# Four attention variants: masks and biases added to the logits by identity matmuls instead of by VectorE

### What does this kernel compute?

```python
def causal_block_attention(q, k, v, scale, log_f_cum=None):  # mla; fox with log_f_cum
    ...
        s = jnp.einsum('bqhd,bkhd->bhqk', q_blk, k).astype(jnp.float32) * scale
        if log_f_cum is not None:
            s = s + (args[2].transpose(0, 2, 1)[..., None] - cum_keys)
        ...
        causal = key_pos[None, :] <= qpos[:, None]
        s = jnp.where(causal, s, -jnp.inf)
        p = jax.nn.softmax(s, axis=-1).astype(v.dtype)
        return jnp.einsum('bhqk,bkhd->bqhd', p, v)

def sliding_window_attention(q, k, v, sinks, scale):          # swa, window of 128 keys
    ...
    mask = (kpos >= 0) & (kpos <= qpos) & (qpos - kpos < SWA_WINDOW)
    s = jnp.where(mask[None, :, None, None], s, -jnp.inf)
    ...
    p = jax.nn.softmax(jnp.concatenate([s, sink], axis=-1), axis=-1)[..., :-1]
    o = jnp.einsum('bnkgqj,bnjkd->bnqkgd', p.astype(v.dtype), vb)

def dsa_attention(q, k, v, q_idx, k_idx, w_idx, top_k, scale): # dsa, top_k = 128
    ...
        score = jnp.where(key_pos[None, None, :] <= qpos[None, :, None], score, -jnp.inf)
        _, idx = lax.top_k(score, top_k)
        ...
        s = jnp.einsum('bqhd,bqkhd->bqhk', q_blk, k_sel).astype(jnp.float32) * scale
        ...
        p = jax.nn.softmax(s, axis=-1).astype(v.dtype)
```

### What does the change do?

For every head the mask or bias is now added by TensorE: after the logits' product an identity matmul accumulates into the same bank. That is the mask table over the last 128 columns (mla, the first blocks of swa and dsa), over 256 (later blocks of swa), the table of kept keys over all n columns (later blocks of dsa), and for fox the cumulative forget gates over all n columns, then the mask that was there before. VectorE's pass becomes a plain minimum over the bank, which it no longer writes. The logits of dsa now wait on TensorE for the table of kept keys. The tables "causal" and "upto" are 896 columns wide instead of 512, and "hidden" (512) is gone. A semaphore that only VectorE incremented is gone too.

```diff
--- before.py
+++ after.py
@@ -69,7 +69,7 @@
 TAB2 = {}
 _n = 0
 for _name, _w in [("cos64", 512), ("sin64", 512), ("cos32", 512), ("sin32", 512), ("rot64", 128), ("rot32", 128),
-                  ("causal", 512), ("hide", 256), ("hidden", 512), ("upto", 512)]:
+                  ("causal", 896), ("hide", 256), ("upto", 896)]:
     TAB2[_name] = (_n, _n + _w)
     _n += _w
 NTAB2 = _n
@@ -419,7 +419,7 @@
         P = [PB[:, i, :] for i in range(8)]
 
         slab_loaded = [sem(f"slab_loaded{s}") for s in range(2 * RING)]
-        at_pe, at_dve, at_act, pe_steps, dve_steps = (sem(n) for n in ("at_pe", "at_dve", "at_act", "pe_steps", "dve_steps"))
+        at_pe, at_dve, at_act, pe_steps = (sem(n) for n in ("at_pe", "at_dve", "at_act", "pe_steps"))
         rk_pe, rk_dve, rk_act, rk_pool = (sem(n) for n in ("rk_pe", "rk_dve", "rk_act", "rk_pool"))
         kv_staged, kv_stored, k_loaded, v_loaded, g_loaded = (sem(n) for n in ("kv_staged", "kv_stored", "k_loaded", "v_loaded", "g_loaded"))
         ex_filled, ex_drained, ex_drained_act = (sem(n) for n in ("ex_filled", "ex_drained", "ex_drained_act"))
@@ -1806,7 +1806,7 @@
 
                     out = at_ready(l, "fg", h, after=[("dve", "lf", 2)])
                     for j in range(4):
-                        m = mm(out[:, 128 * j:NX], lf[:, j, h:h + 1].to_broadcast([128, 128]), tab2("upto")[:, 0:512 - 128 * j], j, 4)
+                        m = mm(out[:, 128 * j:NX], lf[:, j, h:h + 1].to_broadcast([128, 128]), tab2("upto")[:, 384:896 - 128 * j], j, 4)
                     m.then_inc(at_pe, ak.one("fg", h))
 
                 def logits(u, pair):
@@ -1814,17 +1814,22 @@
                     v, i = ATTENTION[u]
                     k0, k1 = span(v, i)
                     n = k1 - k0
-                    outs = [at_ready(l, "L", u, h) for h in pair]
-                    parts = len(factors(v, 0))
-                    for part in range(parts):
+                    outs = []
+                    for h in pair:
+                        outs.append(at_ready(l, "L", u, h, after=[("dve", "keep", i)] * (v == "dsa" and i > 0)))
+                    for part in range(len(factors(v, 0))):
                         for out, h in zip(outs, pair):
                             q, key = factors(v, h)[part]
-                            m = pe.matmul(out[:, 0:n], q[rows_of(h), 128 * i:128 * i + 128], key[rows_of(h), k0:k1], start=(part == 0), stop=(part == parts - 1 and v != "fox"))
-                            if part == parts - 1 and v != "fox":
-                                m.then_inc(at_pe, ak.one("L", u, h))
-                    if v == "fox":
-                        for out, h in zip(outs, pair):
-                            pe.matmul(out[:, n - 128:n], ident, tab2("hidden")[:, 384:512], start=False, stop=True).then_inc(at_pe, ak.one("L", u, h))
+                            pe.matmul(out[:, 0:n], q[rows_of(h), 128 * i:128 * i + 128], key[rows_of(h), k0:k1], start=(part == 0), stop=False)
+                    for out, h in zip(outs, pair):
+                        if v == "dsa" and i > 0:
+                            m = pe.matmul(out[:, 0:n], ident, ranks[i], start=False, stop=True)
+                        else:
+                            if v == "fox":
+                                pe.matmul(out[:, 0:n], ident, cumk[:, h, 0:n], start=False, stop=False)
+                            hidden = min(n, 256) if v == "swa" else 128
+                            m = pe.matmul(out[:, n - hidden:n], ident, tab2("hide")[:, 256 - hidden:256], start=False, stop=True)
+                        m.then_inc(at_pe, ak.one("L", u, h))
 
                 def turned(u, h):
 
@@ -3234,18 +3239,7 @@
                     n = span(va, i)[1] - span(va, i)[0]
                     low = lows[u % 2][:, h:h + 1]
                     v.wait_ge(*at_done("pe", l, "L", u, h))
-                    if va == "fox":
-                        v.wait_ge(*at_done("act", l, "fg", h))
-                        added = cumk[:, h, 0:n]
-                    elif va == "dsa" and i > 0:
-                        added = ranks[i]
-                    elif va == "swa" and i > 0:
-                        added = tab2("hide")
-                    else:
-                        added = tab2("hidden")[:, 512 - n:512]
-                    bank = at_bank("L", u, h)[:, 0:n]
-                    v.sem_inc(dve_steps)
-                    m = v.tensor_tensor_reduce(bank, bank, added, 1.0, 3e38, ALU.add, ALU.min, low)
+                    m = v.tensor_reduce(low, at_bank("L", u, h)[:, 0:n], AX, ALU.min)
                     if va == "swa":
                         v.drain()
                         m = v.tensor_tensor(low, low, sink[:, h:h + 1], ALU.min)
@@ -3664,13 +3658,12 @@
             else:
                 rot[r - half, r] = 1.0
         t2[f"rot{d}"] = rot
-    x = np.arange(512)[None, :] - 384
+    x = np.arange(896)[None, :] - 384
     q = p[:, None]
     t2["causal"] = np.where(x <= q, 0.0, NEG)
     x2 = np.arange(256)[None, :] - 128
     t2["hide"] = np.where((x2 <= q) & (q - x2 < 128), 0.0, BIG)
-    t2["hidden"] = np.where(x <= q, 0.0, BIG)
-    t2["upto"] = (np.arange(512)[None, :] >= q) * 1.0
+    t2["upto"] = (x >= q) * 1.0
     pack = lambda t, order: np.ascontiguousarray(np.concatenate([t[n] for n in order], 1).astype(f))
     first = np.zeros((128, 4096))
 
```

### What does the profiler show before the change?

The page is one execution under the profiler, slowest core; times in us unless marked ns, Lnnn a source line. Parts: engine busy times, 40 slices in busy tenths (PEclk is TensorE's granted clock), DMA queues, the critical chain, the costliest instruction groups (busy, mean ns, idle before and its releaser), DMA issues.

```text
span 3900.1 us, 84410 instructions
## 1 busy us (share of the span) xinstructions
PE 3682.8 (94%) x35482; PEld 2315.5 (59%) x35482; DVE 1581.0 (41%) x3424; ACT 794.4 (20%) x1801; POOL 727.2 (19%) x621
## 2 busy tenths in 40 slices
PE   5999999999989889899999999999999999999998
PEld 4544444445547777773443434465888744658887
DVE  1421211226466666663121133462545434625453
ACT  2210000011035555552000011061000010610000
POOL 3200000000024444430000000002343300023433
PEclk9999999999999999999999999999999999999999
DMA  9279999982210000003899991101222211012221
GB/s 371 108 286 355 351 354 361 347 344 105 85 63 18 17 14 19 17 14 151 354 429 429 428 389 45 65 23 44 87 87 87 95 44 65 23 44 87 87 87 44
DMA packets 56339, 626.17 MB, mean 161 GB/s; under 512 B 5904, under 2 KB 9232, under 8 KB 20496
## 3 DMA queue, kind: packets, MB, share of 16 engines
q1 hardware_dynamic: 49664, 599.41, 38.8%
q0 software_dynamic: 3968, 14.16, 1.3%
q10 hardware_dynamic: 2448, 8.91, 0.6%
HBM read 604.37 MB, written 18.09 MB: 160 GB/s over the span
## 4 chain that ended last, share of the span: by engine, by line
PE 83%; DVE 6%; issue 4%; DMA 3%; ACT 2%; DVEq 1%; SPq 0%; ACTq 0%; PEld 0%; PEldq 0%
PE bank L946 68%; PE bank L1440 11%; DMA work<-slabs 2%; DMA ring<-slabs 2%; PE bank L1822 1%; PE bank L974 1%; PE bank L1495 1%; PE bank L1835 1%; DVE hx L2596 1%; DVE work L2572 0%; DVE resc L2819 0%; DVE work L2581 0%; DVE work L2941 0%; DVE work L2774 0%; ACT work L2470 0%
## 5 line engine op out<-in xcount | busy, mean ns | idle before, releaser
L946 PE MATMUL bank<-ring,work 128*32 128x256 f32 (+3 forms) x7002 | 763.9, 438 | 63.0 <-DMA ring<-slabs 54.5
L946 PE MATMUL bank<-work 128*128 128x256 f32 (+7 forms) x3478 | 718.9, 418 | 28.1 <-ACT work L2479 15.8
L946 PEld LDWEIGHTS bank<-work 128*128 128x128 f32 (+3 forms) x3478 | 465.5, 179 | 271.9 <-issue 211.2
L946 PEld LDWEIGHTS bank<-ring,work 128*32 128x32 f32 (+2 forms) x7002 | 316.1, 123 | 485.7 <-issue 389.4
L946 PE MATMUL bank<-hx,ring 128*128 128x512 f32 (+1 forms) x1344 | 484.3, 514 | 4.8 <-DVE hx L2596 2.8
L946 PE MATMUL bank<-work,ring 128*128 128x256 f32 (+1 forms) x1616 | 480.3, 455 | 6.6 <-DVE work L2882 3.5
L946 PEld LDWEIGHTS bank<-work,ring 128*128 128x128 f32 x1616 | 305.9, 190 | 174.5 <-issue 132.0
L946 PEld LDWEIGHTS bank<-hx,ring 128*128 128x128 f32 x1344 | 253.5, 190 | 223.5 <-issue 201.5
L3568 POOL TENSOR_TENSOR work<-ring 128x512 f32<-128x512 f32 (+1 forms) x44 | 69.4, 1578 | 1588.2 <-ACT work L2047 1190.7
L2572 DVE TENSOR_TENSOR work<-work,bank 128x256 f32<-128x256 f32 x240 | 91.8, 416 | 383.3 <-ACT work L2550 379.7
L1440 PE MATMUL bank<-work 64*64 64x64 f32 x9216 | 193.2, 224 | 33.3 <-issue 21.9
(11 more groups left out here) (353 smaller groups left out, 4609.9 us busy)
## 6 DMA issues: line engine op xcount, KB each, us to landing
ring<-slabs SPq DMA_DIRECT2D x228, 2048.0 KB, 9.8
work<-slabs SPq DMA_DIRECT2D x48, 2048.0 KB, 18.3
work<-kv SPq DMA_DIRECT2D x18, 384.0 KB, 3.0
kv<-work SPq DMA_DIRECT2D x2, 3072.0 KB, 15.7
kv<-work ACTq DMA_DIRECT2D x6, 512.0 KB, 16.7
resx<-xT SPq DMA_DIRECT2D x1, 2048.0 KB, 11.1
kv<-work POOLq DMA_DIRECT2D x1, 2048.0 KB, 7.1
work<-kv POOLq DMA_DIRECT2D x1, 2048.0 KB, 27.8
```

The lines of the kernel that those rows point to most:

```text
L946: return pe.matmul(out, lhsT, rhs, start=(k == 0), stop=(k == n - 1))
```

### How fast was the old version?

| | us |
|---|---|
| median of 3 runs | 3901.91 (3895.69 to 3906.3) |
| the profiled execution's own time | 3901.91 |
| its span | 3900.1 |
| PE busy | 3682.8 (94%) |
| PEld busy | 2315.5 (59%) |
| DVE busy | 1581.0 (41%) |
| ACT busy | 794.4 (20%) |
| POOL busy | 727.2 (19%) |

### What happened to the run time?

The edit cost 0.79% of the run time.

The changed kernel takes 3931.59 us (median of 4 runs, 3930.11 to 3935.48) against 3901.84 us before (4 runs). The ratio is 1.0079, with a 95% interval of 1.0065 to 1.0091, so it is slower by about 30 us.

The account below looks back on a forecast made before the run. The prediction took TensorE to set the pace of both layers' attention stages. Added columns 54.9 us, less 16 us of filled idle time and 3 us for VectorE, gave +36 us: 3938 us, between 3918 and 3956.

Parts of the forecast that it names:

- The main cause: Attention stage, both layers: TensorE sets the pace, busy 84.9 of 95 us, and the change moves the additions onto it.
- The columns: Attention stages, TensorE: 31744 added identity-matmul columns in both layers, 0.44 us per 256 columns, adding 54.9 us.
- The idle time: Attention stages: TensorE idles about 10 us a layer; new matmuls fill much of it, taking 16 us off both layers.
- VectorE's shorter pass: Attention stages: VectorE loses accumulator read and bank write, 20 to 25 us of its time; 3 us taken off.
- The way to the other side: Attention loop of reduction, exponential, transpose: its latency sets the stage; shorter reductions return 26 us, about 3895 us; faster: chance 0.09.

### Why was the prediction right, and what its terms measured?

The forecast was 3938 us, slower with a chance of 0.85; the time was 3931.59 us, inside the range of 3918 to 3956 and slower by a ratio of 1.0079 (1.0065 to 1.0091).

**The main cause held.** The kernel became slower because the added identity matmuls lie on TensorE, which was already busy 90% of the two attention stages. The forecast said so: the change puts columns onto the engine that sets the stage's pace. With the added identity matmuls alone, VectorE's pass left as it was, the two attention stages took 31.3 us longer (236.4 us against 205.2) and the program's ratio was 1.0069. With the short pass alone and no added matmul they took 2.4 us less. The full change took 28.2 us more, 0.7 us less than the two together.

**The columns, forecast at 54.9 us, were about 52.** The rate was taken from a run of 48 records, 0.44 us for a matmul of 256 columns. With the last identity matmul issued twice, 25600 more columns brought 41.9 us of busy time, 0.419 us for 256; the change's 31744 columns are then 52.0 us, an estimate. The parts that had the full clock in both kernels agree: in mla, fox and dsa the change raised TensorE's busy time by 40.4 us for 24576 columns, 0.420 us for 256 (0.51 in mla, 0.39 in fox, 0.42 in dsa). The Trainium skill's "FP8 and Floating Point Precision", section "TensorE Precision Notes", gives four passes of the array for a true fp32 matmul; at 2.4 GHz 0.419 us is 3.9 cycles a column, so the trace agrees.

**The idle time was of the right size.** The forecast let the new matmuls fill 16 us of TensorE's idle time, and took off 3 us more for VectorE's shorter pass. Before, TensorE stood idle for 20.5 us in the two stages (10.5 and 9.9; the forecast had read 10 us a layer from windows that end 7 us before the first stage does); after, for 3.3 us. So 17.2 us of the new work fell where it had waited, with the shorter pass's effect in it, against 19 in the sum. Where it stood idle is where the change was cheap: mla and swa had 10.7 us of idle and cost 4.0 us for 11264 columns, while fox had 1.5 us and cost 14.0 us for 10240. Dsa had 8.3 us of it and cost 10.2 us for as many.

**The step that was missing is the clock, 6 to 7 us.** The sum had no term for it. The columns make 52.0 us, but TensorE's busy time rose by 45.4 us only. The difference lies in swa, where it rose by 5.1 us for 7168 columns that make 11.7 us at that rate. In the kernel before the granted clock was below full in swa, 0.93 in the first layer and 0.81 in the second, which is 24.26 us times 0.07 plus 26.46 us times 0.19, 6.7 us of full clock. The changed kernel has 1.00 there in both layers. So a part of the new matmuls was paid by others that now run at twice the rate. The sum that the trace gives is 52.0 - 6.6 - 17.2 = 28.2 us, where the forecast had 54.9 - 16 - 3 = 36. It closes by itself, as busy and idle time make the whole; what rests on the estimated rate is only how the 45.4 us are parted into columns and clock. Swa is the only variant that came out shorter in sum, by 0.6 us, in spite of its 7168 new columns.

This is how the drop looks in the kernel before, second layer, in windows of swa: TensorE is busy for 1.02 of 2.60 us, and then the granted clock is 0.50, 1.2 of 2.4 GHz, for a stretch in which it is busy throughout.

```profile
3358.00:3360.60 2.60, 1.02 (x8) 0.88 (x8) 2.28 (x10) 1.90 (x8) 0.00 (x0) 0.97 0.01 3
3360.60:3364.80 4.20, 4.20 (x19) 3.14 (x18) 3.06 (x13) 3.04 (x12) 0.00 (x0) 0.50 0.00 0
3364.80:3371.80 7.00, 7.00 (x35) 5.24 (x34) 3.79 (x17) 3.70 (x14) 0.00 (x0) 0.58 0.00 0
```

The same logits, two heads of 256 keys, in the timelines of both kernels, before and then after:

```profile
3360.69 1.22 PE L1822 MATMUL bank<-work 64*128 64x256 f32 x4
```
```profile
3380.41 0.70 PE L1823 MATMUL bank<-work 64*128 64x256 f32 x4
```

That the added matmuls keep the clock up, and not VectorE's shorter pass, was tried both ways: with the short pass alone swa stayed at 0.93 and 0.81, with the matmuls alone it was at 1.00 in both layers. How much of the 6.7 us of clock was time on the path wasn't isolated, as no run restored the clock without adding work that counts. The kernel before gives an estimate: its second swa, at 0.81, has TensorE busy 2.80 us longer than its first, at 0.93, and takes 2.20 us longer, while the other three parts repeat to 0.01 us. By that, some three quarters of the clock's loss is time on the path, about 5 of the 6.7 us. The Trainium skill's "TensorE: Matmul & The Clock Gate", section "A second HAM failure mode: psum-queue depth-cycling", tells of a kernel whose frequent short idles between groups of matmuls throw the clock back to the low level, and this trace shows the like: TensorE's longest wait in that part is 1.6 us, and the low clock follows about 1 us behind it.

**The way to the other side was shown to be wrong.** As the strongest case for a faster kernel the forecast named a loop of reduction, exponential and transpose whose latency might set the stage, so that shorter reductions give back 26 us. The short pass alone gave 2.4 us. VectorE's busy time in the stages fell by 5.0 us (120.90 to 115.85), not by the 20 to 25 us that the forecast put on the pass: its records of the pass and its accumulator read add up to 77.0 us before and 58.0 after, but the reads overlapped the passes around them in part, so that they were never that much time of the engine.

### What carries over to other kernels?

Before work is moved to another engine, read how that engine stands in the very stage: here TensorE was busy 90% of it and VectorE 59%, and the move traded a pass that hardly shortened for 52 us of matmuls. An identity matmul in float32 cost 1.6 ns a column over 128 partitions once TensorE had no idle time left. Even in mla and swa, which had half of the idle time, the move wasn't a gain (7.0 us more with the change made for these alone). The first dose fills idle time and looks cheap (0.9 ns a column here); issuing the same matmul twice shows the real price.

### What did the runs show of the hardware?

- More work can raise TensorE's clock at the same place: swa went from a granted clock of 0.81 to 1.00 with 3584 columns added, and its 26.46 us became 25.04. Without them the same loop had 0.93 in one layer and 0.81 in the other. So it was in every trace: 1.00 in both layers of the four kernels with the added columns in swa, 0.93 and 0.81 in the two without.
- Nor is a full clock in one variant safe for the next: with the change made for mla and swa only, the clock fell in the second layer's dsa (0.95, 1.3 us) and not in the first's.
- VectorE's minimum over a PSUM bank took 424 ns for 256 columns (mean), about what the pass took that also read a second operand and wrote the bank (435 ns). What the change saved was the accumulator read, a record of 141 ns.
